# Turning the experts' hidden rows in 32x32 blocks on VectorE instead of on TensorE

## What was changed

For all pairs but the last of a layer, VectorE writes `ht_l` and `ht_c` straight from `hs_l` and `hs_c`, in 32 instructions a pair, each of which turns a row of 32x32 blocks: 16 that read 32 partitions x 256 elements and 16 that read 32 partitions x 128 elements. TensorE's turns and ScalarE's copies stay for the last pair of each layer only.

```diff
@@ TensorE
-                    pe.wait_ge(h_ok, i * 2 + (2 * pb + part + 1))
+                    pe.wait_ge(h_ok, 2 * (pb + i) + part + 1)
...
-                        for s in gate_up(n0, at, x, 1 - par):
-                            if s < 2:
-                                h_turn(i, s)
+                        for _ in gate_up(n0, at, x, 1 - par):
+                            pass
@@ ScalarE
-                    act.wait_ge(htr_mm, i * 2 + (2 * pb + 1))
+                    if more:
+
+                        act.wait_ge(ht_ok, i * 2 + 2 * (pb + 1))
+                        silu(i * PAIR_USES + (LAYER_USES * layer + 12), 3 * par)
+                        return
+                    act.wait_ge(htr_mm, 2 * layer + 1)
                     copy(ht_l.rearrange("p (h m) n -> p h (m n)", h=2), ps[:, 6:8, :], ht_ok)
-                    act.wait_ge(htr_mm, i * 2 + 2 * (pb + 1))
+                    act.wait_ge(htr_mm, 2 * layer + 2)
                     copy(ht_c.rearrange("p k n -> p (k n)"), ps[:, 6, :], ht_ok)
-                    if more:
-                        silu(i * PAIR_USES + (LAYER_USES * layer + 12), 3 * par)
@@ VectorE
+                def hidden_turned(i):
+                    for part, (src, out, nb) in enumerate(((hs_l, ht_l, KB), (hs_c, ht_c, 4))):
+                        eng.wait_ge(h_ok, i * 2 + (2 * pb + part + 1))
+                        blocks = src.rearrange("p (k u j) -> p k u j", k=nb, u=4)
+                        for q in range(4):
+                            for u in range(4):
+                                ins = v.transpose(out[u * CG:(u + 1) * CG, :, q * CG:(q + 1) * CG],
+                                                  blocks[q * CG:(q + 1) * CG, :, u, :])
+                        ins.then_inc(ht_ok, 1)
...
                     hidden(i, y)
-                    if not more:
+                    if more:
+                        hidden_turned(i)
+                    else:
```

More of the change, by code:

```diff
@@ L1013, in h_turn @@
                     else:
-                        pe.wait_ge(ht_ok, i * 2 + (2 * pb + 1))
+                        pe.wait_ge(ht_ok, 2 * (pb + i) + 1)
                         for b in range(4):
```

## The computation

```python
xe = xt[idx]
h = jax.nn.silu(jnp.einsum('ecd,edf->ecf', xe, w_gate)) * jnp.einsum('ecd,edf->ecf', xe, w_up)
ye = jnp.einsum('ecf,efd->ecd', h, w_down) * g[..., None].astype(xn.dtype)
out = jnp.zeros_like(xt).at[idx.reshape(-1)].add(ye.reshape(-1, D))
```

## Baseline

| what | before |
|---|---|
| median of 3 runs | 1832.52 us (1831.05 to 1832.76) |
| span of the profiled execution | 1829.2 us |
| TensorE matmul busy, whole span | 1659.2 us, 91% |
| VectorE busy, whole span | 600.4 us, 33% |
| 480 to 540 us, 600 to 660 us, 1480 to 1540 us, 1600 to 1660 us: TensorE busy in each | 60.00 us of 60 |
| the same stretches: granted clock of TensorE | 1.00 |
| the same stretches: DMA share, GB/s | 1.01, 405 to 410 |
| the same stretches: VectorE busy | 9.05 to 9.56 us of 60 |
| 1400 to 1700 us: the weight queue waiting for TensorE | 272.1 us in 55 waits |
| weight loads, median from issue to landing | 11.1 to 13.3 us for 2 MB |
| gather of the context rows issued at 1537.57 us: from issue to landing | 14.2 us |
| TensorE waiting for the gather of rows, whole span | 28.0 us in 4 waits |

### Profiler output for the unedited kernel

The page is one execution under the profiler, slowest core; times in us unless marked ns, Lnnn a source line. Parts: engine busy times, 40 slices in busy tenths (PEclk is TensorE's granted clock), DMA queues, the critical chain, the costliest instruction groups (busy, mean ns, idle before and its releaser), DMA issues.

```text
span 1829.2 us, 30770 instructions
## 1 busy us (share of the span) xinstructions
PE 1659.2 (91%) x13341; PEld 769.2 (42%) x13341; DVE 600.4 (33%) x1159; ACT 364.5 (20%) x764; POOL 313.2 (17%) x403
## 2 busy tenths in 40 slices
PE   4999788499999999999899688894999999999997
PEld 1888465133333333332278466582233333333322
DVE  4387565211011011111386477555111210210102
ACT  3477732000000000000232266411000000000000
POOL 1134201100110110111031188201101101111110
PEclk9999889699999999999899799896999999999999
DMA  9411635999999999999520401326999999999993
GB/s 353 147 70 47 251 143 225 407 381 385 394 407 412 402 405 404 410 406 365 218 83 1 190 24 47 116 92 254 350 400 389 405 410 397 406 415 399 406 347 115
DMA packets 57933, 524.98 MB, mean 287 GB/s; under 512 B 12607, under 2 KB 12895, under 8 KB 25038
## 3 DMA queue, kind: packets, MB, share of 16 engines
q1 hardware_dynamic: 47808, 490.36, 66.2%
q0 software_dynamic: 8176, 27.08, 5.3%
q10 hardware_dynamic: 1822, 5.64, 0.8%
HBM read 500.50 MB, written 22.55 MB: 286 GB/s over the span
## 4 chain that ended last, share of the span: by engine, by line
PE 80%; DVE 9%; DMA 4%; ACT 4%; issue 2%; POOL 1%; SPq 0%; DVEq 0%; POOLq 0%; ACTq 0%
PE ps L970 36%; PE ps L974 18%; PE ps L889 4%; PE ps L1231 4%; DMA W<-x_hat,gi_c 2%; PE ps L899 2%; PE ps L1260 2%; DMA ring<-in_mod_w 1%; PE ps L1277 1%; PE ps L1293 1%; PE ps L793 1%; PE ps L997 1%; PE ps L1115 1%; PE ps L1137 1%; PE ps L1116 1%
## 5 line engine op out<-in xcount | busy, mean ns | idle before, releaser
L970 PE MATMUL ps<-ring,W 128*32 128x512 f32 x4608 | 554.3, 599 | 3.9 <-issue 2.6
L974 PE MATMUL ps<-ring,W 128*16 128x512 f32 x2304 | 302.0, 596 | 0.0
L970 PEld LDWEIGHTS ps<-ring,W 128*32 128x32 f32 x4608 | 146.4, 111 | 335.8 <-issue 333.7
L1316 ACT ACTIVATE W<-ps 128x512 f32<-128x512 f32 (+5 forms) x136 | 71.3, 541 | 890.0 <-PE ps L1012 707.7
L1846 DVE TENSOR_TENSOR W<-ps,amod 128x1024 f32<-128x1024 f32 (+1 forms) x32 | 28.5, 891 | 487.0 <-PE ps L997 365.2
L970 PE MATMUL ps<-over_rows,W 128*32 128x512 f32 x1536 | 182.7, 593 | 0.0
L974 PEld LDWEIGHTS ps<-ring,W 128*16 128x16 f32 x2304 | 68.0, 98 | 178.8 <-issue 178.8
L1855 DVE TENSOR_TENSOR W<-ps,W 128x1024 f32<-128x1024 f32 x16 | 19.6, 1225 | 278.1 <-PE ps L974 278.1
L974 PE MATMUL ps<-over_rows,W 128*16 128x512 f32 x768 | 100.0, 592 | 0.0
L970 PEld LDWEIGHTS ps<-over_rows,W 128*32 128x32 f32 x1536 | 48.3, 110 | 108.1 <-issue 107.7
L626 POOL DMA_INDIRECT x_mid<-W,si_l x14 | 20.1, 1436 | 363.9 <-DVE W L1866 299.5
(11 more groups left out here) (293 smaller groups left out, 2229.0 us busy)
## 6 DMA issues: line engine op xcount, KB each, us to landing
ring<-in_moe_w_down SPq DMA_DIRECT2D x52, 2048.0 KB, 11.7
ring<-in_moe_w_up SPq DMA_DIRECT2D x48, 2048.0 KB, 13.3
ring<-in_moe_w_gate SPq DMA_DIRECT2D x44, 2048.0 KB, 11.3
ring<-in_mod_w SPq DMA_DIRECT2D x48, 1024.0 KB, 7.6
over_rows<-in_moe_w_gate SPq DMA_DIRECT2D x20, 2048.0 KB, 11.1
over_rows<-in_moe_w_up SPq DMA_DIRECT2D x16, 2048.0 KB, 11.8
over_rows<-in_moe_w_down SPq DMA_DIRECT2D x12, 2048.0 KB, 13.0
ring<-in_rg_w_in SPq DMA_DIRECT2D x8, 1024.0 KB, 19.0
```

The costliest lines, as they stand in the source:

```text
L970: nc.tensor.matmul(ps[q * CG:(q + 1) * CG, bank + n, :], lat(q, k), expert_slots(slots[q // 2], 1)[:, 0, cols], start=(k == 0), stop=(k == ...
L974: mm = nc.tensor.matmul(ps[q * CG:q * CG + CC, bank + 2, :], ctx(a, k), expert_slots(slots[a], 1)[:, 0, h * D + n * 512:h * D + (n + 1) * ...
L1316: nc.scalar.activation(out, in_, ACT.Copy).then_inc(done, n)
```

## Measured

Faster: a run takes 1.1% less time than it did.

| what | before | after |
|---|---|---|
| median | 1831.78 us (4 runs, 1830.24 to 1832.76) | 1811.01 us (4 runs, 1809.14 to 1815.22) |
| ratio | | 0.9886, 95% interval 0.9874 to 0.9899 |
| span of the profiled execution | 1829.2 us | 1807.9 us |
| TensorE busy, instructions | 1659.2 us, 13341 | 1633.8 us, 13173 |
| VectorE busy | 600.4 us | 764.9 us |

The kernel is 20.8 us, 1.1%, faster. VectorE has 164.5 us more to do and TensorE 25.4 us less. That it is TensorE's that count is shown by the first experiment.

What follows compares the result with a forecast made beforehand. TensorE was taken to set the pace in the experts' stage, with the DMA engines as full. 1832.5 us less 26.3 for the turns plus 3 taken back gave 1809 us, range 1804 to 1826.

Steps and rivals of the forecast that it cites:

- TensorE's term: Experts' stage: removing two groups of turns saves 1.16 and 0.72 us, 1.88 us in each of 14 pairs, 26.3 us.
- VectorE's turns, 12 us a pair in 18.4 us of room: 32 added turns a pair, 0.44 and 0.32 us each, fit between the hidden product's end and the down product's start.
- The strongest way to slower: 32-bit block turns at 1.23 and 0.68 us, 30.6 us a pair; TensorE waits 12.2 us, kernel 1977 us; slower 0.11.
- The weights, 3% faster and a backlog hidden by the buffers: Weights must arrive 3% faster; loads issued some 41 us ahead land in 12, hiding at most 13 us a layer.
- The 3 us taken off: Allowance of 3 us off the saving, for late gathered rows and weights that must arrive faster.
- only 0.6 us of room was left there: Between the gathered rows' landing and their turn on TensorE, 0.6 us of 2.5 us of room is left.
- That VectorE's turns now run beside GpSimd's issue: At the gather of rows, VectorE's turns beside GpSimd's issue may take back some gain; no separate size given.

Runs made afterwards that it cites:

- the first experiment: The changed kernel with TensorE's two groups of turns put back in their old places, read by nobody: 1832.34 us, 1.0004 of the kernel before.

## Review

### Why the prediction held, and which of its terms was off

**The main cause.** The kernel is faster because 168 turns fewer stand in TensorE's stream, which sets the pace in the experts' stage: each pair of experts but the last of a layer takes 63.72 us where it took 65.6 us. With these turns put back alone, unused, the kernel took 1832.3 us, against 1831.7 us before the change and 1811.0 us with it. ScalarE's copies stayed away in that kernel too, so they were worth nothing that these times show.

**TensorE's term, 1.88 us in 14 pairs, 26.3 us: right.** It was read from the distance of equal groups of matmuls across a turn, not from the turns' own durations. Those add up to 1.09 + 0.66 us and leave out part of the gap around them. The distance from pair to pair fell by just this 1.88 us wherever no wait came in.

**VectorE's turns, 12 us a pair in 18.4 us of room (from the end of the hidden product to the start of the down product): right.** They took 12.25 us, 0.436 us for 256 elements and 0.303 us for 128, against 0.44 and 0.32 us forecast from plain operations. That is (436 - 303) / 128 = 1.04 ns an element. The Trainium skill, in "Vector Engine (DVE) Microarchitecture Reference", section 3.8, has the 32x32 transpose run at one element per cycle per lane, and "VectorE: DVE Perf Modes", Specifications, gives a clock of 0.96 GHz; the measured slope agrees. With the turns left out but for 1 in 16 the kernel took 1811.9 us, so in their idle time they are free. The room was real as well: with every block turned twice TensorE waited 5.9 us in each of the 14 pairs and the kernel took 1917.9 us. The strongest way to slower, a turn at a fraction of the plain rate, did not come about.

**The weights, 3% faster and a backlog hidden by the buffers: right.** From the start to the end of a layer the loads' median time to landing grew from between 10 and 15 us to between 19 and 21 us, where it was 10 to 14 us at the end of a layer before, and TensorE never waited for weights in the experts' stage. The forecast had a load issued some 41 us ahead of its use; in the changed kernel it was some 37 us, still well above 21. The buffers hold eight loads, and they turned a rate that the DMA engines did not quite keep up with into a delay that nobody felt in seven pairs.

**The 3 us taken off: about right for what it named, and as much again went unnamed.** The gain was 20.8 us, 5.5 us short of 26.3. What was named, TensorE waiting for gathered rows, cost 2.8 us in the traced execution of the changed kernel, all in the second layer. The forecast had seen that only 0.6 us of room was left there, but the 3 us were not worked out from it, so that the size fits is in part luck. With the gather issued ahead of the scatters these waits were gone, every pair took 63.7 us, and the kernel took 1808.5 us. That VectorE's turns now run beside GpSimd's issue, named as a possible reason, had no part in it: with VectorE's turns left out the waits were still there, 3.0 us of them. The loop of two scatters and a gather, some 43 us long, had been only 2.5 us shorter than TensorE's work beside it, so a pair that is 1.88 us shorter runs into it wherever the transfers take a microsecond longer than usual.

The other 2.7 us were at nothing in the forecast, and their cause stays open. They are no accident of one execution: with the turns put back the median rose by 21.3 us and not by 23.5, and with the early gather it lay 23.2 us below that of the kernel before and not 26.3. The traces show one candidate, TensorE's clock in the last pair of a layer, where it has three short waits (1.35, 1.2 and 0.69 us) around its two small groups of turns, in the same way in every kernel. The timeline of the kernel before, second layer, at the group behind them:

```profile
1792.24 1.92 PE L970 MATMUL ps<-ring,W 128*32 128x512 f32 x16 [0.69 <-ACT W L1316]
...
1794.84 1.90 PE L970 MATMUL ps<-ring,W 128*32 128x512 f32 x16
```

and of the kernel after:

```profile
1769.25 3.45 PE L970 MATMUL ps<-ring,W 128*32 128x512 f32 x16 [0.69 <-ACT W L1315]
...
1773.55 1.90 PE L970 MATMUL ps<-ring,W 128*32 128x512 f32 x16
```

The step is 4.30 us in place of 2.60, a loss of 1.7 us at a granted clock of 0.57 (1769 to 1773 us). The kernel before lost it in the first layer but not in the second, the one with the turns put back in the second but not in the first. The four kernels without these turns in the other pairs lost 1.7 us or more in both layers. That is 1.7 us more an execution, if it is so in every launch; with one trace of each kernel it is not shown. The two profiled spans differ by 21.3 us, and that is 26.3 - 2.8 - 1.7 - 1.3 + 0.8: the changed execution reached its first gather 1.3 us later (331.69 against 330.39 us), ahead of anything that the change touches and so by chance, and from the last pair of the first layer to the first output of the second it was 0.8 us quicker than the turns account for.

### What to carry to other kernels

In this kernel, work on the engine that sets the pace cost its distance in that engine's stream, and the distance of equal groups across it measured it; the same work on an engine that idles was free, as it ended before the next reader, so reckon the room first. A saving that recurs in a loop then has to be held against every other loop that turns beside it: here a chain of dependent scatters and a gather had 2.5 us to spare and was the next limit, and moving the gather ahead of the scatters took it away. A transfer whose buffers are deep enough may run behind for a while at no cost, and its growing time to landing shows how far behind it is.

### What the runs showed of the hardware

GpSimd's issue of the gathers was not held up by turns on VectorE. In the changed kernel one pair of gathers was issued at 1519.57 and 1520.89 us, in the midst of the turns (1512.20 to 1524.45 us), and took 1.01 and 0.90 us, as in the kernel before. The Trainium skill, in "SBUF — State Buffer", Who interferes with whom, says that a VectorE instruction with at most one SBUF input, outside the two-port modes, does not contend with GpSimd; the trace agrees.

TensorE's clock fell to its lower level behind a wait of 5.90 us in the kernel with doubled turns (granted 0.50 from 1542 to 1546 us), and behind a series of short waits around two small groups of turns in the last pair of a layer (granted 0.52 from 1771 to 1773 us in the changed kernel). In the kernel before, the same place of the second layer showed 1.00 throughout, and that of the first layer 0.50 (871 to 873 us). So the same short waits cost 1.7 us in some executions and nothing in others; over six traces with two layers each they cost nothing twice, both times in a kernel whose other pairs had TensorE's turns.
